# Pooling mixer of a two-block transformer: when two engines evict the products, split a weight tile and update x

## The diff under test

On ACT and DVE all eight h slices are made first; the first product is copied ahead of the split at ("pool", 1), not behind it; and the two updates (on ACT, squares) of group g-1 stand directly behind the copy of product g, ahead of that of product g+1. PE's and POOL's order, all sizes and all waits keep their form.

```diff
     def act_pool(...):
         act_tiles(("pool", 0))
-        act_second_h(N, L, 1, work, Hh, range(0, 6))
+        act_second_h(N, L, 1, work, Hh, range(0, NK))
+        product(0)
         act_tiles(("pool", 1))
-        product(0)
-        act_second_h(N, L, 1, work, Hh, range(6, NK))
-        product(1)
-        product(2)
-        act_norm_step(M, 0)
-        act_norm_step(M, 1)
-        product(3)
-        for k in range(2, NK):
-            act_norm_step(M, k)
+        for g in range(1, 4):
+            product(g)
+            act_norm_step(M, 2 * g - 2)
+            act_norm_step(M, 2 * g - 1)
+        act_norm_step(M, 6)
+        act_norm_step(M, 7)
 
     def dve_pool(...):
         dve_tiles(("pool", 0))
-        dve_second_h(N, work, range(0, 6))
+        dve_second_h(N, work, range(0, NK))
+        product(0)
         dve_tiles(("pool", 1))
-        product(0)
-        dve_second_h(N, work, range(6, NK))
         DVEQ.wait_ge(*at("dve_own", "pool gate"))
-        product(1)
-        product(2)
-        update(0)
-        update(1)
-        product(3)
-        for k in range(2, NK):
-            update(k)
+        for g in range(1, 4):
+            product(g)
+            update(2 * g - 2)
+            update(2 * g - 1)
+        update(6)
+        update(7)
```

## The computation

```python
a = _modulate(_rmsnorm(h, norm1_g[1]), shift, scale)
for g, win in enumerate((2, 4, 8, 16)):
    mean = (cs[:, hi] - cs[:, lo]) / (hi - lo)      # window mean over tokens, group g
    d_g = mean - a[..., 256 * g:256 * g + 256]
    y_g = d_g @ pool_w[g]                            # 256 x 256
h = h + gate * (concat(y_g) * pool_scale)
h = h + gate2 * (square(relu(_modulate(_rmsnorm(h, norm2_g[1]), ...) @ w1)) @ w2)
out = _rmsnorm(h, final_g)
```

## Where the time went without the edit

| what | value |
|---|---|
| median of 3 | 3089.05 us (3086.55 to 3095.82) |
| profiled execution | 3098.23 us |
| its span | 3096.9 us |
| PE busy | 2914.6 us (94%) |
| DVE, ACT, POOL busy | 52%, 35%, 10% |
| mean granted TensorE clock | 0.968 |
| chain that ended last, by engine | PE 87%, DVE 6%, ACT 4%, issue 2% |

### Its profile

How to read it: one execution, slowest core, us unless ns; L and a number is a source line. 1 busy time by engine, 2 the same in 40 slices (tenths; PEclk the granted TensorE clock), 3 DMA queues, 4 the chain that set the end, 5 groups by cost and what they waited for, 6 DMA issues and landing times.

```text
span 3096.9 us, 39458 instructions
## 1 busy us (share of the span) xinstructions
PE 2914.6 (94%) x15918; PEld 2274.9 (73%) x15918; DVE 1612.4 (52%) x2496; ACT 1076.4 (35%) x1799; POOL 316.2 (10%) x347
## 2 busy tenths in 40 slices
PE   7989999999999988999899998998799999799998
PEld 4766667888888856766677776776568887678886
DVE  2645444656566655754544445537645555344333
ACT  3245443412222242643432335214442223343222
POOL 1022220300000030320201002001310000110000
PEclk8999999999999999999999998999999999799999
DMA  6223001556565411001222321211035555122222
GB/s 262 86 69 103 8 15 48 170 193 214 169 208 188 157 55 40 15 15 55 93 89 89 102 90 60 92 55 55 19 100 168 173 174 162 50 75 96 94 92 80
DMA packets 88476, 315.72 MB, mean 102 GB/s; under 512 B 9991, under 2 KB 12295, under 8 KB 88040
## 3 DMA queue, kind: packets, MB, share of 16 engines
q1 hardware_dynamic: 59040, 213.94, 20.8%
q10 hardware_dynamic: 29256, 99.26, 9.8%
HBM read 311.06 MB, written 2.10 MB: 101 GB/s over the span
## 4 chain that ended last, share of the span: by engine, by line
PE 87%; DVE 6%; ACT 4%; issue 2%; POOL 1%; DMA 1%; SPq 0%; ACTq 0%; DVEq 0%; POOLq 0%
PE bank L669 43%; PE bank L673 21%; PE bank L1110 4%; PE bank L1127 3%; PE bank L1171 3%; PE bank L2843 1%; PE bank L1949 1%; PE bank L1687 1%; PE bank L1571 1%; PE bank L1119 1%; ACT t L1209 1%; PE bank L2935 1%; PE bank L730 1%; PE bank L738 1%; DVE t L1248 1%
## 5 line engine op out<-in xcount | busy, mean ns | idle before, releaser
L669 PE MATMUL bank<-t 128*128 128x512 f32 (+1 forms) x6432 | 1747.2, 372 | 32.4 <-DVE t L2449 12.6
L669 PEld LDWEIGHTS bank<-t 128*128 128x128 f32 x6432 | 1114.6, 189 | 293.1 <-issue 59.7
L673 PE MATMUL bank<-t 128*128 128x512 f32 (+1 forms) x3216 | 1074.1, 373 | 4.6 <-POOL t L931 4.5
L673 PEld LDWEIGHTS bank<-t 128*128 128x128 f32 x3216 | 556.3, 189 | 121.5 <-POOL t L931 10.5
L489 ACT ACTIVATE t<-t 128x1024 fp32r<-128x1024 f32 x350 | 367.4, 1053 | 703.1 <-PE bank L673 458.1
L499 DVE TENSOR_TENSOR t<-t 128x1024 fp32r<-128x1024 f32 x350 | 430.7, 1234 | 337.4 <-ACT t L489 335.4
L686 DVE SCALAR_TENSOR_TENSOR t<-bank,t 128x512 f32<-128x512 f32 x192 | 129.6, 693 | 354.7 <-PE bank L673 337.8
L587 DVE SCALAR_TENSOR_TENSOR t<-t 128x1024 f32<-128x1024 f32 x176 | 210.3, 1222 | 2.4 <-DMA t<-in_mod 2.3
L1026 DVE TENSOR_TENSOR t<-t 128x512 f32<-128x512 f32 (+1 forms) x128 | 98.5, 769 | 178.3 <-ACT t L1002 178.3
L1311 POOL TENSOR_SCALAR t<-t 128x768 f32<-128x768 f32 (+3 forms) x160 | 125.7, 788 | 555.5 <-DVE t L1279 555.4
L1002 ACT ACTIVATE t<-bank 128x512 f32<-128x512 f32 (+1 forms) x128 | 83.1, 650 | 243.0 <-PE bank L673 241.7
(11 more groups left out here) (296 smaller groups left out, 2220.0 us busy)
## 6 DMA issues: line engine op xcount, KB each, us to landing
t<-in_mod ACTq DMA_DIRECT2D x176, 512.0 KB, 3.9
t<-in_l0fc SPq DMA_DIRECT2D x64, 512.0 KB, 4.2
t<-in_l1fc SPq DMA_DIRECT2D x64, 512.0 KB, 3.3
t<-in_s0fc SPq DMA_DIRECT2D x64, 512.0 KB, 4.1
t<-in_s1fc SPq DMA_DIRECT2D x64, 512.0 KB, 3.3
t<-in_mod SPq DMA_DIRECT2D x48, 512.0 KB, 4.7
t<-in_mixin SPq DMA_DIRECT2D x24, 512.0 KB, 3.3
t<-in_l0in SPq DMA_DIRECT2D x12, 512.0 KB, 3.6
```

Of the source, the lines that this page charges most:

```text
L669: pe.matmul(acc.ap[:, o:o + m], w[:, ws], Hh[:, k, o:o + m], start=k == 0 and w is hi, stop=False)
L673: ins = pe.matmul(acc.ap[:, o:o + m], hi[:, ws], Hl[:, k, o:o + m], start=False, stop=k == NK - 1)
```

## Timing with the edit

| | before | after |
|---|---|---|
| median of 9 | 3089.76 us (3086.55 to 3095.82) | 3076.88 us (3073.27 to 3085.68) |
| profiled execution | 3098.23 us | 3074.20 us |
| its span | 3096.9 us | 3072.9 us |
| PE busy | 2914.6 us | 2895.5 us |
| mean granted clock | 0.968 | 0.975 |

The account below looks back on a forecast made before the run. PE was taken to bound the stage, standing still three times for copies and updates held back by in-order DVE and ACT. 3089 less 5.9 us of waits less 6 us of clock gave 3077 us, range 3069 to 3085.

Parts of the forecast that it names:

- the clock's step: Pool stage: the slow pooled matmuls may stay fast without standstills; some 9.5 us, of which two thirds, 6 us, were counted.
- The waits: Before pooled 0, 1 and 2: PE's standstills of 3.18, 1.53 and 1.53 us shrink or go, 2.9 plus 3.0, 5.9 us gained.
- The 0.3 us that was to stay: Before pooled 0: ACT's copy of product 0 done at about 2669.7 us, PE's 48 matmuls at 2669.5; about 0.3 of 3.18 stay.
- The step that missed: Pool stage: only two thirds of some 9.5 us counted, 6 us, as pooled matmuls alone might let the clock fall.
- its 9.5 us: Pool stage, full clock term: 2.75 plus 2.78 us for pooled matmuls, about 4 us for products and sums of squares.
- Its "3.6 us": Pooled matmuls: 28 should take 3.6 us at the full clock, as fourteen take 1.80, against 6.35 and 6.38 us.
- its 4 us for the rest: Pool stage: about 4 us, an estimate, gained on the products and sums of squares caught in the slow stretches.
- The way to slower: Pool stage: clock falls once, stays lower to its end; some 10 us more outweigh the waits, about 3093 us; slower: 0.03.

## Review

### Why the prediction was right, and where its reasons missed

The main cause of the 13 us: TensorE no longer stands still between the first product and the last pooled slice. Some half of the gain is the standing still (6.24 us), the other half (6.5 and 9.3 us in two pairs of traces, 5.8 and 10.0 us without the first products, which the change doesn't touch) is that TensorE's clock no longer falls behind it. Pooled 0, 1 and 2 are the multiplications by the bands for the first three groups.

- **The time.** Forecast were 3077 us (3069 to 3085) from 3089; measured were 3076.88 us, 0.9958 of before. The sum was 5.9 us of waits and 6 us of clock; that it came out within 1 us is in part luck, as the clock's step shows.
- **The waits.** The step said that the three waits (3.18, 1.53 and 1.53 us) come from in-order engines: ACT and DVE sit in front of a weight tile's split before they copy the first product, and in front of the next product's copy before they free a pooled bank. Right. All three are gone in the trace of after, 6.24 us and not 5.9. The 0.3 us that was to stay did not: ACT's copy of the first product ended at 2661.08 us, ahead of the products' end at 2661.63, which took 7.96 us and not the 7.28 that the estimate used. The Trainium skill says that the queues of ScalarE, VectorE and GpSimd are strict FIFO, first in, first out (PSUM — Partial Sum Buffer, Engine vs sequencer instructions); the trace agrees: before, DVE idled up to 2670.72 us in front of the split, 8.5 us into the stage, while after it copied the first product 5.2 us into it, as soon as that was made.
- **The clock as a second term.** The step said that the clock falls behind the standstills and may stay up without them. Right in kind, and the run that settles it is the one that keeps every wait to 0.1 us: with TensorE fed 44 idle matmuls (their result is overwritten) in the three standstills the kernel took 0.9978 of before (0.9966 to 0.9990), 7 us less, at a granted clock of 1.00 from the first of them to the last pooled slice. With the updates moved alone, the 3.18 us stayed and pooled 0 still took 6.06 us; with the first product moved alone, it took 3.30 us. Both slow stretches were said to begin shortly after a standstill. The first began inside it: the clock was at 0.50 from 2672.2 us on and pooled 0 started at 2672.64; the second began 2.1 us behind the end of one.
- **The step that missed** is the reason for counting two thirds of the clock term, "as pooled matmuls alone might let the clock fall". They did not: in all eight traces every fall of the clock in this stage began within a standstill or at most 2.1 us behind its end, and from the first pooled matmul to the last there was none in the two traces of the changed kernel and in the filled one. The term is smaller than the first trace's 9.3 us for another reason. The slow stretches of the kernel before vary: a second trace of it had a stage of 45.52 us, not 48.43, with the same waits. The forecast took one trace for the size, and there its 9.5 us held: beside the first trace of after, pooled 0 took 3.05 us more, the slow 28 matmuls of pooled 2 and 3 took 2.98 more, and the other groups caught in the slow stretches 3.46 more. (Its "3.6 us" for 28 pooled matmuls was too much, 3.30 and 3.40 were measured, and its 4 us for the rest made up for it.) By luck the discount for a wrong reason then met the average: 6 us counted, 13 less 6.24 or 6.8 us measured.
- **The way to slower**, a clock that falls once and stays down to the end of the stage (3093 us), was seen in no trace of the changed kernel.
- **The parts.** Moving the updates alone gave 8 us (5 by the medians) and moving the first product's copy alone 11 (12 by the medians), which sum to more than the 13 of both. The intervals reach 4 to 6 us to either side, so that this is no finding by itself; by the stage, from the first product to the last sums of squares, the parts are worth 6.3 and 9.7 us against the mean of before (46.98 us), and both together 14.1, which is nearly a sum.
- **Why the clock term varies.** The Trainium skill describes a clock gate whose default state is the lower level, with activity releasing it, and says that where it switches differs between runs of one kernel (TensorE: Matmul & The Clock Gate, Part 1, What's actually happening). The traces agree that it falls with rest and that this differs between runs: in this stage the clock fell only in or behind standstills, and the stage of the same kernel took 48.43 and 45.52 us. That activity releases it shows less plainly. In the first trace of before TensorE was busy from 2672.64 us on, with pooled matmuls and then products, and the clock still stayed at 0.50 up to 2682.3 us; in the second trace the stretch behind the same wait ended sooner, at 2679.0 us of that trace, 7.8 us behind the start of pooled 0 and not 9.7. The windows view of before, within that stretch:

```profile
2673.00:2682.00 9.00, 9.00 (x43) 9.00 (x43) 1.33 (x3) 3.41 (x5) 2.55 (x2) 0.50 0.01 2
```

So the length of a slow stretch varies too, and not only whether one comes.

Left open: when a wait of 1.53 us lowers the clock. With both such waits open, four traces show no fall behind the first and a fall behind the second in three. Open too is what ends a slow stretch, and so its length. Of the 8.5 us between the two profiled executions ahead of the stage, where both kernels run the same code, about half goes with a lower granted clock there (0.95 against 0.97 between 1800 and 2000 us); the rest is not settled.

### What to carry to other kernels

Where TensorE bounds a stage, price a wait in front of it twice: by its length, and by the rows of the matmuls behind it, compared with the same shape elsewhere. On in-order engines, look for an instruction that waits for TensorE's newest work and stands ahead of one whose input has long been there; here swapping the two cost nothing. If it is not clear whether the clock or the wait is what counts, fill the standstill with idle matmuls: here that moved the clock and left the waits as they were, to 0.1 us.

### What the runs showed of the hardware

- A standstill of 3.18 us behind 48 matmuls was followed by the lower level, 1.2 GHz (granted clock 0.50), in three traces of three, from 0.5 us before its end to 1.0 us behind it; 28 pooled matmuls then took 5.54 to 6.35 us instead of 3.30. Where 2.79 us of the same time were filled by 22 matmuls, or the wait was gone, they took 3.30 to 3.37 us in five traces of five.
- A standstill of 1.53 us was followed by the lower level in some executions and not in others. The 28 pooled matmuls behind the second one took 3.95 and 6.38 us in two traces of the kernel before, 3.71 and 3.40 in two of the kernel with the first product's copy moved alone; 3.40 is the time with no fall.
- The three waits were the same to 0.01 us in two traces of the kernel before, the matmul times near them were not. For the second, a single trace was only a sample.
